# Down matrices of the experts issued by ScalarE on a queue of its own

## The edit

The down matrices of steps 2 to 65 are no longer issued by SP. ScalarE issues them, in turn e after it has evacuated its half of the down product of step e-1, and waits there until TensorE has finished both halves. ScalarE reads the experts of the last two steps from the table itself. The up matrices, the first two down matrices, those of steps past the 66th and all other loads stay with SP.

```diff
-            def refill_dn(e, s, step):
-                src = expert_dn(e)
-                dn_read = (step - 1) * HALVES if isinstance(step, int) else eng.snap((step - 1) * HALVES)
-                eng.wait_ge(dn_full, dn_read)
-                eng.dma_start(wdn[s], src).then_inc(dn_in[s], 16)
-
             refill_up(2, 0, 2)
             refill_up(3, 1, 3)
             for e in range(1, U):
                 refill_up(e + 3, (e + 3) % 2, e + 3)
-                refill_dn(e + 1, (e + 1) % 2, e + 1)
             with eng.Fori(1, NE // U - 1) as i:
                 for s in range(U):
                     e_up = eng.snap(i * U + (s + 3))
-                    e_dn = eng.snap(i * U + (s + 1))
                     refill_up(e_up, (s + 3) % 2, e_up)
-                    refill_dn(e_dn, (s + 1) % 2, e_dn)
...
@@ -612,7 +603,6 @@
                 if e == STEPS - 2:
                     eng.wait_ge(up_lo, 2 * (STEPS - 1))
                     load_gate(0)
-                refill_dn(expert_of[e + 1], (e + 1) % 2, e + 1)
...
+            def refill_dn(expert, e, s):
+                read = HALVES * (e - 1) if isinstance(e, int) else eng.snap((e - 1) * HALVES)
+                src = expert_dn(expert)
+                eng.wait_ge(dn_full, read)
+                eng.dma_start(wdn[s % 2], src).then_inc(dn_in[s % 2], 16)
+
+            def turn(e, s, first=False, last=False, next_expert=None):
...
                 if not first:
                     down_evac(e - 1, (s - 1) % U)
+                if not first and not last:
+                    refill_dn(e + 1 if next_expert is None else next_expert, e + 1, s + 1)
...
+                    turn(eng.snap(i * U + s), s)
+            eng.wait_ge(routes, 1)
+            listed = [eng.value_load(xtab[0:1, 0, j:j + 1], min_val=0, max_val=NE - 1) for j in range(2)]
+            for e in range(NE - U, STEPS):
+                turn(e, e % U, last=(e == STEPS - 1), next_expert=listed[e + 1 - NE] if NE <= e + 1 < STEPS else None)
```

More of the change, by code:

```diff
@@ L893, in gate_hi_part @@
                 act.activation(gate_hi[c // 4][:, c % 4, :], wpg[c // 4][:, c % 4, :], ACT.Copy, scale=gain_p[:, c:c + 1]).then_inc(wpg_hi, 1)
-            def turn(e, s, first=False, last=False):
+            def refill_dn(expert, e, s):
[4 more added lines that the diff above has]
+            def turn(e, s, first=False, last=False, next_expert=None):
                 if not last:
```

## What the kernel has to compute

```python
def expert_block(args):
    xb, e = args
    return (jax.nn.silu(xb @ w1[e]) * (xb @ w3[e])) @ w2[e]
```

## Where the time went without the edit

| what | value |
|---|---|
| time, median of 3 | 1104.61 us (1104.36 to 1105.97) |
| profiled execution: time, span | 1103.74 us, 1102.1 us |
| TensorE busy | 1021.2 us, 93% |
| VectorE busy | 818.7 us, 74% |
| ScalarE busy | 580.2 us, 53% |
| GpSimd busy | 191.8 us, 17% |
| up matrices (L580 and L548), 132 loads | 1024 KB each, median 7.7 us from issue to landing |
| down matrices (L586 and L551), 66 loads | 1024 KB each, median 11.6 us |
| SP's queue | 255.54 MB, 60.7% of the DMA engines' time in the span |

### Its profile

The page is one execution under the profiler, slowest core; times in us unless marked ns, Lnnn a source line. Parts: engine busy times, 40 slices in busy tenths (PEclk is TensorE's granted clock), DMA queues, the critical chain, the costliest instruction groups (busy, mean ns, idle before and its releaser), DMA issues.

```text
span 1102.1 us, 14854 instructions
## 1 busy us (share of the span) xinstructions
PE 1021.2 (93%) x4502; PEld 734.6 (67%) x4503; DVE 818.7 (74%) x1364; ACT 580.2 (53%) x809; POOL 191.8 (17%) x173
## 2 busy tenths in 40 slices
PE   4999787699988999999999999999999999999796
PEld 3787455577535777777777777777677777766385
DVE  6644887664577787877878878878787787767797
ACT  5223876511124655655665665565565566555556
POOL 3111120310000211221221221221122123111000
PEclk8999988799998999999999999999999999999998
DMA  7332020232307899999999998998898899998771
GB/s 210 106 111 77 1 77 0 95 154 101 128 23 271 317 358 360 361 369 358 365 363 354 359 350 348 350 356 334 338 357 333 336 363 364 386 407 316 305 309 77
DMA packets 69521, 290.60 MB, mean 264 GB/s; under 512 B 22384, under 2 KB 22896, under 8 KB 43376
## 3 DMA queue, kind: packets, MB, share of 16 engines
q1 hardware_dynamic: 50192, 255.54, 60.7%
q0 software_dynamic: 19008, 33.60, 8.1%
q10 hardware_dynamic: 288, 1.05, 0.3%
HBM read 286.97 MB, written 38.80 MB: 296 GB/s over the span
## 4 chain that ended last, share of the span: by engine, by line
PE 77%; DVE 15%; ACT 4%; issue 2%; DMA 1%; POOL 0%; SPq 0%; POOLq 0%; ACTq 0%; DVEq 0%
PE PS L1986 21%; PE PS L1964 11%; PE PS L1966 11%; PE PS L1965 11%; PE PS L1951 5%; PE PS L1720 3%; PE PS L1721 3%; PE PS L1722 3%; PE PS L1974 2%; DVE wl L1027 2%; DVE h L1521 1%; DVE h L1520 1%; PE PS L1861 1%; PE PS L1926 1%; DVE mx L1156 1%
## 5 line engine op out<-in xcount | busy, mean ns | idle before, releaser
L1332 DVE TENSOR_TENSOR ul<-RU,uh 128x2048 fp32r<-128x2048 f32 x132 | 296.6, 2289 | 46.7 <-ACT uh L853 46.7
L853 ACT ACTIVATE uh<-RU 128x2048 fp32r<-128x2048 f32 x132 | 246.2, 1926 | 3.8 <-issue 3.8
L1986 PE MATMUL PS<-WD,WK 128*128 128x512 f32 x528 | 239.1, 596 | 2.7 <-issue 2.2
L1964 PE MATMUL PS<-ul,xgh 128*128 128x512 f32 x528 | 213.6, 404 | 0.0
L1966 PE MATMUL PS<-uh,xgl 128*128 128x512 f32 x528 | 207.6, 393 | 0.0
L1965 PE MATMUL PS<-uh,xgh 128*128 128x512 f32 x528 | 206.5, 391 | 0.0
L1986 PEld LDWEIGHTS PS<-WD,WK 128*128 128x128 f32 x528 | 100.5, 191 | 104.1 <-issue 98.4
L1651 POOL DMA_INDIRECT routed<-WK,ixd x66 | 68.0, 1030 | 522.5 <-DVE WK L1348 493.3
L841 ACT ACTIVATE xgh<-PS 128x512 fp32r<-128x512 f32 x132 | 71.7, 595 | 95.3 <-PE PS L1951 95.3
L1348 DVE TENSOR_SCALAR WK<-PS,wgt 128x512 f32<-128x512 f32 x66 | 49.6, 751 | 91.1 <-PE PS L1986 91.1
L1966 PEld LDWEIGHTS PS<-uh,xgl 128*128 128x128 f32 x528 | 99.7, 189 | 22.2
(11 more groups left out here) (271 smaller groups left out, 1356.9 us busy)
## 6 DMA issues: line engine op xcount, KB each, us to landing
RU<-in_w_dram SPq DMA_DIRECT2D x132, 1024.0 KB, 7.7
WD<-in_w_dram SPq DMA_DIRECT2D x66, 1024.0 KB, 11.6
TL<-routed SPq DMA_DIRECT2D x16, 1024.0 KB, 12.6
wraw<-in_w_in_dram SPq DMA_DIRECT2D x20, 512.0 KB, 4.7
wraw<-in_w_out_dram SPq DMA_DIRECT2D x8, 512.0 KB, 4.9
TL<-in_w_ple_gate_dram SPq DMA_DIRECT2D x2, 2048.0 KB, 10.5
h<-in_x_dram SPq DMA_DIRECT2D x4, 512.0 KB, 6.7
swu<-in_ws_dram SPq DMA_DIRECT2D x2, 1024.0 KB, 5.9
```

The lines of the kernel that those rows point to most:

```text
L853: act.activation(up_half(uh[w][:, :], g), up_half(RU[:, w, :], g), ACT.Copy).then_inc(up_hi, 1)
L1332: v.tensor_tensor(up_half(ul[w][:, :], g), up_half(RU[:, w, :], g), up_half(uh[w][:, :], g), ALU.subtract).then_inc(up_lo, 1)
L1964: pe.matmul(up_bank(s % 2), xh, up_cols(ul[w][:, :], c), start=(c == 0), stop=False)
L1986: mm = pe.matmul(PS[:, 6 + n, :], hTe[:, s % 2, c, :], wdn[w][:, c, n * BANK:(n + 1) * BANK], start=(c == 0), stop=(c == FC - 1))
```

## On the chip

Change in run time: +0.72%.

The changed kernel takes 1111.75 us (median, 1111.12 to 1114.42) where the kernel before takes 1104.48 us in the same comparison: ratio 1.0072, 95% interval 1.0047 to 1.0096, so 7.3 us slower. The profiled execution after took 1114.42 us, with a span of 1112.7 us; that of before took 1103.74 us.

What follows compares the result with a forecast made beforehand. TensorE was taken to set the time in the expert stage, busy 102.00 of 102.00 us. A transpose 1 to 4 us late plus about 1.5 us of clock made net about +3 us: 1107.3 us, between 1102.3 and 1111.0.

Steps and rivals of the forecast that it cites:

- No effect in the steady steps: Steady steps of the expert stage: ScalarE's idle time hides an issue of some 0.3 us, matrices land early; nothing expected.
- The wait for down matrix 61 goes: Near step 61: with its own queue the matrix passes the backlog; TensorE's 2.23 us wait goes, hidden transpose at about 984.2.
- Up matrix 63 lands 3 to 6 us later: Near step 61: down matrices 61 and 62 share the engines with it, so it lands at 982 to 985, not 978.74.
- From the landing to the hidden product 7.2 us, and then the transpose: After up matrix 63 lands: 7.2 us to the hidden product's end; transpose at 989 to 992, a loss of 1 to 4 us.
- The cost of the clock: After TensorE's wait for the hidden product, now 5 us or more: lower granted clock costs about 1.5 us.
- The sum: Transpose 1 to 4 us late, plus about 1.5 us of clock: net about +3 us.
- The way to the other side: Up matrix 63 still lands near 979, hidden product at 986, kernel about 1102.5 us; chance of over 0.2% faster 0.18.

## Looking back

### Why the prediction was wrong in size and right in mechanism

The forecast was a slower kernel, 1107.3 us in a range up to 1111.0; it came out at 1111.75, just above the range, with a loss of 7.3 instead of about 3 us. The step that failed is the delay of the up matrices of step 63: forecast 3 to 6 us, measured 7.8 us.

**Main cause.** The extra time is one wait and the slower matmuls behind it: TensorE stands still for 9.55 us until the hidden product of step 62 is there, because the up matrices of step 63 (up matrix 63) land late, as the down matrices of steps 61 and 62, on ScalarE's own queue, took DMA time ahead of them. With the last five down matrices put back on SP, and all others left to ScalarE, the kernel took 1103.98 us against 1104.01 before. With only down matrix 61 of the two on ScalarE's queue it took 1108.36 us, and the wait was 3.69 us. With the 2 MB of tail loads that SP issues ahead of up matrix 63 moved behind the last up matrix, four of these steps took 39.92 us with ScalarE's queue and 39.47 without, where the changed kernel takes 52.01 and the kernel before 43.63.

**No effect in the steady steps: right.** From down product 1 to down product 60 both kernels take 615.33 us. TensorE is busy for 102.00 of 102.00 us in the middle of it, and ScalarE's issue of 0.34 us falls into its idle time.

**The wait for down matrix 61 goes: right.** Issued by ScalarE it landed about 10 us after its issue, not 18.5 as before, and the 2.23 us wait and the 1.9 us of slower matmuls behind it were gone.

**Up matrix 63 lands 3 to 6 us later: right in kind, and the term that was too small.** From its issue to its first use took 23.8 us instead of 16.05, 7.8 us more. The forecast counted only the two down matrices. The DMA engines moved 3.32 MB more in that time, at 416 GB/s before and 420 after: 2.10 MB of down matrices, which at 0.42 MB a microsecond are 5.0 us and within the forecast, but also 0.82 MB of gathers and scatters, issued by GpSimd in the meantime, and 0.41 MB of SP's own queue, together 2.9 us. The Trainium skill, page "DMA: Bandwidth & Descriptors", section "Queues, rings and completion order", says that each DMA engine takes turns between the queues that have work, a packet at a time; by that rule a load on a new queue passes an older backlog, and the trace agrees: the down matrices of steps 61 and 62 landed after 9.8 to 10.9 us while up matrix 63, issued 0.25 us ahead of the first of them, took up to 23.4 us where it took up to 15.6 before. The same page of the Trainium skill, section "Issuing engines are not separate DMA queues", says that loads of all issuers share the same 16 engines, so that only issue time is saved. The nearly equal rate in both kernels agrees; but a second issuer here also changed which load came first, and the kernel became 7.3 us slower.

**From the landing to the hidden product 7.2 us, and then the transpose: right.** It was 988.09 to 995.31, 7.2 us again: ScalarE's split, VectorE's split, then the product. Both engines take the split of step 63 before the sigmoid and product of step 62, and TensorE needs the latter first. The wait for an up matrix that TensorE wants only a little later thus stops what it wants at once.

**The cost of the clock: too small.** 1.5 us was set for the slower matmuls after the wait. The granted clock was 0.67 from 985.8 to 1001.2 us, a mean between the two levels of 1.2 and 2.4 GHz. After TensorE had stood still for 9.55 us, the two transposes and thirteen matmuls that followed took 6.0 us (995.37 to 1001.39), one matmul in 0.43 us, where the same ones of before took about 3.2 from 988.22 on, one in 0.23: 2.8 us more.

**The sum.** The forecast put the transposes of step 62's hidden product, which TensorE does next, 1 to 4 us late, and 1.5 us of clock on top. That adds up to 2.5 to 5.5 us, around 4, where it said about 3. Measured, they start 5.55 us late (995.37 against 988.22, less the 1.6 us by which the whole stage starts later), and the clock adds 2.8 us. This is the 8.4 us between down products 60 and 65 in the traces, beside 7.3 us in the medians. Counted from the waits it comes out nearly the same: 9.55 and 2.8 us, less the 4.2 us that the old wait and its slower matmuls had cost, are 8.2 us.

**The way to the other side** (the queues share so that up matrix 63 is no later) did not come about: with both down matrices on ScalarE's queue the up matrix was used 23.8 us after its issue and with only number 61 there 18.0 us, against 16.05 before.

### What to carry to other kernels

One queue is also an order, and here that order put what was needed first ahead of what was needed later. Before giving some loads a queue of their own, look for the place where the queue is longest, list what is behind what, and ask who needs which first: the engines move no more bytes in a microsecond (416 and 420 GB/s here), so whatever passes makes something else late, and the load that is overtaken also waits for what else comes in the meantime, here 0.82 MB of gathers and scatters. Moving the 2 MB of tail loads elsewhere brought no measured gain by itself: behind the last up matrix they stood ahead of the gate matrix of the tail (1108.24 us with ScalarE's queue, 1106.86 without, against 1104.01 before), and behind the first half of that gate matrix the last down matrix came late with ScalarE's queue (1107.11 us, against 1103.64 without).

### What the runs showed of the hardware that was not expected

59 steps of two kernels with different issuers took the same 615.33 us, to the hundredth of a microsecond, while the median landing of an up matrix grew from 7.7 to 9.1 us and that of a down matrix fell from 11.6 to 10.1: a change of transfer times that nobody waits for leaves no trace at all in the time.

The cost of being overtaken was not proportional. With one down matrix on the other queue, up matrix 63 was used 18.0 us after its issue, 1.9 us more than before; with two it was 23.8, another 5.8 us. Each of the two brought 1.05 MB and 0.4 MB more of gathers and scatters, but SP's own queue moved 0.62 MB less with the first (5.07 instead of 5.69 MB) and 1.03 MB more with the second (6.10 MB). About 0.4 MB of the latter had been issued ahead of the up matrix, so part of the step from one to two is the state of the queue in that one execution.
